# DeltaNet decay rows: spread over the partitions through DRAM in place of float matmuls

## The chip, the cores and the metric

The program runs on the 8 cores of one Trainium2 chip, the same instructions on each, with the batch split among them: a core has one prompt sequence of 2048 tokens and 16 sample sequences of 4 tokens. Five engines of a core run their own instruction streams and wait for each other by semaphores: TensorE (PE, with its weight loads shown apart as PEld), VectorE (DVE), ScalarE (ACT), GpSimd (POOL) and SyncE (SP). POOL and SP also issue the transfers, which 16 DMA engines carry out. The metric is the device time of the slowest core in microseconds, as a median over runs. The reader can take times within one profile to 0.01 us, and should remember that matmuls are pipelined, so that 16 of them of 0.27 us each can take 2.0 us together.

## The reference

One layer of a hybrid decoder: a norm, one input projection for three branches (HGRN2, gated DeltaNet, cross-attention), a gated merge, and an FFN. The change lies in the DeltaNet branch. Cut to that:

```
def gdn_chunked(q, k, v, beta, g, s0):        # g = log of the decay, per token and head
    ...
    G = jnp.cumsum(gc, axis=-1)                # running sum of g inside a chunk
    L = jnp.exp(jnp.where(tri, G[..., :, None] - G[..., None, :], -jnp.inf))
    M = jnp.where(strict, jnp.einsum('bhtd,bhsd->bhts', kb, kc) * L, 0.0)
    ...                                        # triangular solve with I + M
    Aqk = jnp.where(tri, jnp.einsum('bhtd,bhsd->bhts', qc, kc) * L, 0.0)
    o = (jnp.einsum('bhtd,bhdv->bhtv', qc * jnp.exp(G)[..., None], S)
         + jnp.einsum('bhts,bhsv->bhtv', Aqk, v_new))
    S = (jnp.exp(GC)[..., None] * S
         + jnp.einsum('bhsd,bhsv->bhdv', kc * jnp.exp(GC - G)[..., None], v_new))
```

G is needed in two layouts: per token on the partitions (one number per token and head), and as rows of 128 or 256 tokens that stand alike on all 128 partitions, since the difference G_t - G_s needs both, and q is held with the head dimension on the partitions, so that exp(G) must be there on each of them.

## The kernel before

The program is one block of five hand-written streams. DeltaNet comes first (some 480 us of the span), then HGRN2 with attention, the merge, the output projection and the FFN. In DeltaNet the prompt is cut into 8 groups of 256 tokens (two chunks of 128, one after the other in the recurrence), and a ninth group holds the 64 sample tokens. Each group passes through steps with a letter: B (gate projections, softplus, the scan that makes the row sums `GT`, 4 heads on 4 partitions), A (q, k, v projections and convolution), G (the decay matrix), P (the products k k and q k), L (the triangular inverse by doubling, 6 levels), R (the recurrence). Up to three groups are in flight: while group j is in L and R, group j+1 is in B, A, G and P.

The order of the instructions on every engine comes from a table of planned times (`GTIMES`, with lags per engine in `GLAGS`): all steps are sorted by their planned time and written out in that order (`gdn_order`, `gdn_all`). It sets the order alone; at run time each instruction waits for its semaphores, in its place in its engine's stream. An engine whose next instruction waits does nothing of what stands behind it.

The steps that the change touches:

- DVE, step B: a scan writes `GT` (tile gGT, 4 partitions x 256, float32).
- PE, step G: six small float32 transposes bring GT and two companions onto the token partitions (tile gtok). Then for each chunk and head a float32 product of a 4x128 selection matrix (`gsel`) with GT puts row h of GT on all 128 partitions, in PSUM: four products per chunk, called Gbc here. The profile shows each float32 product as two rows, so 16 per group.
- DVE, step G: copies gtok to SBUF, then subtracts it from the spread rows: tile gD (D1 in the code), one instruction per chunk.
- ACT, step G: takes exp of the spread rows out of PSUM into `eGbc` (tile geGbc), one instruction per chunk; later exp of gD.
- POOL, step G: adds a mask to gD, then issues six transfers that turn FFN weights to bf16 in DRAM (w_ffn_in_h, w_ffn_out_h), and later multiplies gD by another mask into gT. In step P it adds the identity to gNT; in A it copies three columns of gcext.
- eGbc is read by POOL (gqhT) and by DVE (geGl) about 30 us after it is made.

PE's PSUM banks are given out by the planned times as well (`bank`, `gdn_bank_end`).

Of the kernel before, what the change touches and what calls it, by code (L numbers as in the profile page):

```python
# [205 lines left out]
def bc_free(t_ap, n):  # L206
    ap = [list(x) for x in t_ap.ap]
    if len(ap) >= 2 and ap[-1][1] == 1:
        ap = ap[:-1]
    return AP(t_ap.tensor, t_ap.offset, ap + [[0, n]])  # L210
# [38 lines left out]
def make_level_masks():  # L249
# [64 lines left out]
    "A": (-75.0, -68.1, -63.8, -59.4, -54.0, -49.8, -45.4, -42.8, -40.0, -35.9, -29.7, -26.7, -25.5),  # L314
    "P": (-14.3, -12.4, -10.3, -1.1),
    "B": (-97.5, -81.9),
    "N": (-6.4, -1.6, 3.1, 6.5, 8.5),
    "N_at": -114.0,
    "N_pitch": 5.4,
# [12 lines left out]
def build_program():  # L332
# [42 lines left out]

    w_ffn_in_h = nc.dram_tensor("w_ffn_in_h", [22, 128, 8, 2, 128], BF16, kind="Internal").ap()
    w_ffn_out_h = nc.dram_tensor("w_ffn_out_h", [22, 128, D], BF16, kind="Internal").ap()

    y_prompt = dout("y_prompt", [SEQ, D])
    y_sample = dout("y_sample", [NS * TS, D])  # L380
# [17 lines left out]
    def sig(name, step=1):  # L398
        s = Sig(nc, name, step)
        sigs.append(s)  # L400
        return s
# [270 lines left out]
    g_pool = sig("gdn_pool")  # L672
    c_in = sig("ffn_in_cast", 16)
    c_out = sig("ffn_out_cast", 16)
    g_wz = sig("gdn_z_weights_loaded", 16)
    g_ba = sig("gdn_gate_weights_loaded", 16)
    g_crow = sig("gdn_conv_rows_loaded", 16)
# [11 lines left out]
    def heads(ps, rows, TT):  # L689
        return ps[0:rows, :].rearrange("p (h t) -> p h t", h=4)[:, :, 0:TT]  # L690
# [3 lines left out]

    def gdn_order():
        steps = []
        for stream in "LRGAPB":
            for j in range(len(GW)):
                for s, t in enumerate(GTIMES[stream]):
                    steps.append((GTIMES["period"] * j + t, len(steps), (stream, j, s)))  # L700
        for ti in range(NX.ntiles):
            for s, t in enumerate(GTIMES["N"]):
                at = GTIMES["N_at"] + GTIMES["N_pitch"] * ti if ti < 2 else GTIMES["N2_at"] + GTIMES["N2_pitch"] * (ti - 2)
                steps.append((at + t, len(steps), ("N", ti, s)))
        for s, t in enumerate(GTIMES["C"]):
            steps.append((t, len(steps), ("C", 0, s)))
        return steps
# [18 lines left out]
    def gdn_bank_end(key):  # L726
        name, j, rest = key[0], key[1], key[2:]
        if name == "x":
            at = ("dve", "N", 4)
            j = rest[0]  # L730
        elif name in ("T", "P"):
            at = ("dve" if name == "T" and rest[1] == 1 else "act", "L", 2 + 3 * (rest[0] - 1) + rest[1])
        elif name == "V":
            at = ("dve", "L", 1 + 3 * (rest[0] - 1))
        elif name == "vn":
            at = ("act", "R", 1 + 2 * rest[0])
        elif name == "zs":
            at = ("dve", "R", 1 + rest[0] if j < 8 else 1)
        elif name == "S":
            at = ("dve", "R", 2 + 2 * rest[0])  # L740
        elif name == "cx":
            at = ("act", "A", rest[0])
        elif name == "cact":
            at = ("dve", "A", 3 + rest[0])
        elif name == "ql":
            at = ("act", "A", 9 + rest[0])
        else:
            at = {"aexp": ("act", "B", 0), "tok": ("dve", "G", 0), "eGbc": ("act", "G", 0), 
                  "NT": ("dve", "P", 0), "Aqk": ("dve", "P", 1), "khat": ("dve", "P", 2), "vbt": ("dve", "P", 3),
                  "T0": ("dve", "L", 0), "nw": ("act", "R", 0), "ln2": ("act", "R", 5), "t1": ("dve", "R", 6)}[name]  # L750
        engine, stream, s = at
        return GAT[stream, j, s] + glate(engine, stream, s)


    def pe_gdn(e):
# [28 lines left out]
        def st_g(j):  # L784
            (tok0, W, TT, cs, is_s) = GW[j]
            ps = bank(g_dve, "tok", j)
            e.wait_ge(k_cst, "cst")
            e.wait_ge(g_dve, "GmT", j)
            for c in cs:
                ts = slice(c * TT, (c + 1) * TT)  # L790
                e.tr(ps[0:TT, 12 * c:12 * c + 4], GT[0:4, ts], C("ident", 4)[:, 0:4])
                e.tr(ps[0:TT, 12 * c + 4:12 * c + 8], GmT[0:4, ts], C("ident", 4)[:, 0:4])
                m = e.tr(ps[0:TT, 12 * c + 8:12 * c + 12], gab[0:4, 0, ts], C("ident", 4)[:, 0:4])
            m.then_inc(*g_pe.up("tok", j))
            for c in cs:
                ps = bank(g_act, "eGbc", j, c)
                for h in range(4):
                    m = e.mm(ps[:, h * 128:h * 128 + TT], gsel[:, h * 128:(h + 1) * 128], GT[:, c * TT:(c + 1) * TT])
                m.then_inc(*g_pe.up("Gbc", j, c))
            yield  # L800

        def st_a(j):
# [196 lines left out]
    def act_gdn(e):  # L999
# [13 lines left out]
        def st_g(j):  # L1013
            (tok0, W, TT, cs, is_s) = GW[j]
            e.wait_ge(g_dve, "tok", j)
            if j > 0:
                e.wait_ge(g_dve, "khat", j - 1, GW[j - 1][3][-1])
            e.act(etok[0:TT, 0:len(cs), :], tok[0:TT, 0:len(cs), 0:8], AF.Exp).then_inc(*g_act.up("etok", j))
            if j > 0:
                e.wait_ge(g_pool, "qh", j - 1)  # L1020
                e.wait_ge(g_dve, "eGl", j - 1)
            for c in cs:
                e.wait_ge(g_pe, "Gbc", j, c)
                e.wait_ge(g_dve, "D1a", j, c)
                e.act(eGbc[:, :, c * TT:(c + 1) * TT], heads(PS[gbk["eGbc", j, c]], 128, TT), AF.Exp).then_inc(*g_act.up("eGbc", j, c))
            yield
            for c in cs:
                e.wait_ge(g_pool, "D1", j, c)
                e.act(D1[c][0:TT, :, 0:TT], D1[c][0:TT, :, 0:TT], AF.Exp).then_inc(*g_act.up("D1", j, c))
            yield  # L1030
            yield
# [145 lines left out]
    def dve_gdn(e):  # L1177
        def st_b(j):
            (tok0, W, TT, cs, is_s) = GW[j]
            e.wait_ge(g_act, "aexp", j)  # L1180
            e.ts(gab[:, :, 0:W], gab[:, :, 0:W], 1e38, None, ALU.min).then_inc(*g_dve.up("cap", j))
            yield
            e.wait_ge(g_dve, "nA")
            e.wait_ge(g_act, "aln", j)
            e.ts(gab[:, 1, 0:W], gab[:, 1, 0:W], gnA[:, 0:1], None, ALU.mult).then_inc(*g_dve.up("gT", j))
            scanm = C("scan4")[0:4, 0:W] if is_s else C("scan128")[0:4, 0:W]
            if j > 0:
                e.wait_ge(g_pe, "Gbc", j - 1, GW[j - 1][3][-1])
            e.wait_ge(g_dve, "gT", j)
            e.scan(GT[:, 0:W], scanm, gab[:, 1, 0:W], 0.0, ALU.mult, ALU.add).then_inc(*g_dve.up("GT", j))  # L1190
            e.wait_ge(g_dve, "GT", j)
            e.tt(gab[:, 0, 0:W], GT[:, 0:W], gab[:, 0, 0:W], ALU.add).then_inc(*g_dve.up("GB", j))
            if is_s:
                gcv = AP(GT, 3, [[WG, 4], [4, NS], [0, 4]])
                r = lambda t: t[:, 0:64].rearrange("p (i t) -> p i t", i=NS)
            else:
                gcv = AP(GT, 127, [[WG, 4], [128, 2], [0, 128]])
                r = lambda t: t[:, 0:W].rearrange("p (c t) -> p c t", c=2)
            e.wait_ge(g_dve, "GB", j)
            e.tt(r(GmT), gcv, r(gab[:, 0, :]), ALU.subtract).then_inc(*g_dve.up("GmT", j))  # L1200
            yield

        def st_g(j):
            (tok0, W, TT, cs, is_s) = GW[j]
            n = len(cs)
            e.wait_ge(g_pe, "tok", j)
            if j > 0:
                e.wait_ge(g_act, "etok", j - 1)
                e.wait_ge(g_dve, "D1a", j - 1, GW[j - 1][3][-1])
            e.copy(tok[0:TT, 0:n, :], PS[gbk["tok", j]][0:TT, 0:12 * n].rearrange("p (c k) -> p c k", c=n)).then_inc(*g_dve.up("tok", j))  # L1210
            e.wait_ge(g_dve, "tok", j)
            for c in cs:
                e.wait_ge(g_pe, "Gbc", j, c)
                if j > 0:
                    e.wait_ge(g_dve, "Aqk", j - 1, GW[j - 1][3][-1])
                    e.wait_ge(g_pool, "T1", j - 1, GW[j - 1][3][-1])
                e.tt(D1[c][0:TT, :, 0:TT], heads(PS[gbk["eGbc", j, c]], TT, TT), bc_free(tok[0:TT, c, 8:12], TT), ALU.subtract).then_inc(*g_dve.up("D1a", j, c))
            yield

        def st_a(j):  # L1220
# [161 lines left out]
    def pool_gdn(e):  # L1382
        e.dma(wba[:, :, :], w_ba).then_inc(*g_ba.up("ba"))
        for g in range(3):
            for i in range(4):
                e.dma(wqkv[:, g, 2 * i:2 * i + 2, :], w_gd[:, g, 2 * i:2 * i + 2, :]).then_inc(*wa_ld[g].up("gdn", i))
        pool_masks(e)
        def st_g(j):
            (tok0, W, TT, cs, is_s) = GW[j]
            negm = C("negB_s", 64) if is_s else C("negG_p")  # L1390
# [103 lines left out]
                    e.dma(whg[:, k, :], w_hg[:, k, :]).then_inc(*wb_ld[k].up("hgrn"))  # L1494
            yield

        gdn_all(e, "pool", {"L": st_l, "R": st_r, "G": st_g, "A": st_a, "P": st_p})


    def sp_gdn(e):  # L1500
# [1480 lines left out]
```

## Time and profile before

| | |
|---|---|
| median of 3 runs | 1682.13 us (1678.29 to 1908.11) |
| the profiled execution | 1679.41 us, its slowest core's span 1677.9 us |
| spans of the 8 cores | 1665.1 to 1677.9 us |
| mean granted TensorE clock of the cores | 0.929 to 0.939 |
| PE busy over the span | 1483.0 us, 88% |
| DVE, ACT, POOL busy | 821.3, 724.5, 532.3 us (49%, 43%, 32%) |
| PE's share of the chain that ended last | 74% |

The page gives busy time by engine for the whole program, which is an average over stages with different limits: the FFN behind DeltaNet is almost all matmul. What a change in DeltaNet is worth has to be read in DeltaNet's own stretch, from the chain of waits and the timelines of the engines there. "PEclk" is the clock that TensorE was granted, as a share of full speed; 0.50 is the lower of its two levels (1.2 GHz), 1.00 the upper (2.4 GHz).

### The profile page before, as it was taken

Reading aid. Unit: us, or ns where it says so; the run is one execution under the profiler, and the core shown is the slowest. Engines: PE = TensorE matmul, PEld = TensorE weight load, DVE = VectorE, ACT = ScalarE, POOL = GpSimd, SP = SyncE. Lnnn points to the kernel's source line nnn. Section 1 sums busy time; section 2 is a strip of 40 time slices with the busy share of each in tenths; the row PEclk is TensorE's granted clock in tenths of the full one; section 3 lists DMA queues with packets and bytes.
Section 4 is the critical chain, followed back from the end, with each engine's and each line's share of the span. In section 5 each row is a group of like instructions: output and inputs, shape, how many; then the busy total and the mean of one; then the engine's idle time right before and its main releaser. Section 6 shows DMA issues by size and latency. Waiting matters only on the chain.

```text
span 1677.9 us, 28141 instructions; the slowest of 8 cores (1665.1 to 1677.9 us)
## 1 busy us (share of the span) xinstructions
PE 1483.0 (88%) x11550; PEld 928.9 (55%) x11550; DVE 821.3 (49%) x1327; ACT 724.5 (43%) x1408; POOL 532.3 (32%) x564
## 2 busy tenths in 40 slices
PE   4668888889848888888879999999999999999996
PEld 3557777778636666676644444445444444444542
DVE  4657677666723777756542222237631432323421
ACT  2665766676743555666642222236311212112221
POOL 4323343434352423221213333347521112112102
PEclk9788999899868987898889999999999999999998
DMA  8463223333196525431481121024561442432311
GB/s 168 110 115 39 45 39 58 58 58 58 30 172 137 157 76 144 97 57 26 76 179 29 32 45 26 7 58 139 192 227 74 147 142 75 151 113 100 130 61 44
DMA packets 43424, 154.89 MB, mean 92 GB/s; under 512 B 6044, under 2 KB 7264, under 8 KB 42208
## 3 DMA queue, kind: packets, MB, share of 16 engines
q0 software_dynamic: 29840, 106.28, 29.2%
q1 hardware_dynamic: 13456, 46.82, 8.3%
q8 instruction: 91, 1.49, 0.4%
q14 instruction: 37, 0.30, 0.1%
HBM read 187.17 MB, written 36.33 MB: 133 GB/s over the span
## 4 chain that ended last, share of the span: by engine, by line
PE 74%; DVE 11%; ACT 9%; DMA 4%; issue 2%; POOL 1%; POOLq 0%; DVEq 0%; ACTq 0%; SPq 0%
PE psum L106 71%; PE psum L111 3%; ACT glnv L116 2%; ACT L116 2%; DMA wkv<-w_mem_kv 1%; DMA xt<-x_prompt 1%; ACT mP L116 1%; DVE hS L121 1%; DVE hth L158 1%; ACT hln L116 1%; DVE gknT L121 1%; DVE gqnT L133 1%; DVE gVb L121 1%; DMA new_gdn_p<-gS 1%; DVE gTn L138 1%
## 5 line engine op out<-in xcount | busy, mean ns | idle before, releaser
L106 PE MATMUL psum<-hnT,wfi 128*128 128x512 bf16 (+1 forms) x1760 | 315.5, 342 | 1.0 <-DVE hnT L121 0.9
L106 PEld LDWEIGHTS psum<-hnT,wfi 128*128 128x128 bf16 x1760 | 147.7, 98 | 167.0 <-issue 1.6
L106 PE MATMUL psum<-xnT,wgate 128*128 128x512 bf16 (+1 forms) x960 | 190.8, 343 | 0.0
L116 ACT ACTIVATE fth<-psum 128x512 f32<-128x512 f32 x110 | 57.5, 523 | 233.2 <-PE psum L106 229.8
L116 ACT ACTIVATE mgth<-psum 128x512 f32<-128x512 f32 (+1 forms) x120 | 62.1, 523 | 196.2 <-DVE mgterm L133 116.5
L133 DVE SCALAR_TENSOR_TENSOR fs<-fth,psum 128x512 f32<-128x512 f32 x110 | 65.4, 594 | 141.3 <-ACT fth L116 140.4
L106 PEld LDWEIGHTS psum<-xnT,wgate 128*128 128x128 bf16 x960 | 82.9, 98 | 92.2 <-issue 1.6
L106 PE MATMUL psum<-wfoa,actT 128*128 128x512 bf16 (+1 forms) x578 | 130.3, 379 | 0.0
L101 POOL DMA_DIRECT2D wfi<-w_ffn_in_h x88 | 47.1, 535 | 230.9 <-PE psum L106 226.7
L106 PE MATMUL psum<-xnT,wqkv 128*128 128x256 bf16 (+1 forms) x864 | 105.7, 281 | 0.9 <-DVE gkhat L121 0.6
L133 DVE SCALAR_TENSOR_TENSOR mgterm<-mgth,psum 128x512 f32<-128x512 f32 (+1 forms) x80 | 47.5, 594 | 110.8 <-PE psum L106 94.5
L106 PE MATMUL psum<-xnT,whg 128*128 128x256 bf16 (+1 forms) x864 | 101.5, 277 | 0.0
L133 DVE SCALAR_TENSOR_TENSOR fyt<-psum,fstat,gpf 128x1024 f32<-128x1024 f32 (+1 forms) x17 | 21.8, 1283 | 149.0 <-ACT fstat L116 149.0
L106 PEld LDWEIGHTS psum<-wfoa,actT 128*128 128x128 bf16 (+1 forms) x578 | 56.9, 99 | 67.7 <-issue 0.4
L106 PEld LDWEIGHTS psum<-xnT,wqkv 128*128 128x128 bf16 x864 | 82.1, 105 | 14.0 <-DVE gkhat L121 0.8
L121 POOL TENSOR_TENSOR fyt<-fyt,hall 128x1024 f32<-128x1024 f32 (+1 forms) x17 | 39.8, 2343 | 151.2 <-DVE fyt L133 151.2
L106 PEld LDWEIGHTS psum<-xnT,whg 128*128 128x128 bf16 x864 | 81.0, 104 | 11.9 <-issue 0.6
L116 ACT ACT_TABLE_LOAD x59 | 75.7, 1283 | 12.4 <-DVE fstat L143 6.7
L121 POOL TENSOR_TENSOR mgacc<-mgacc,mgterm 128x512 f32<-128x512 f32 (+1 forms) x40 | 43.0, 1075 | 113.0 <-DVE mgterm L133 113.0
L133 DVE SCALAR_TENSOR_TENSOR actT<-fs,psum 128x512 bf16<-128x512 f32 x110 | 65.4, 594 | 25.9 <-PE psum L106 22.3
L116 ACT ACTIVATE fjunk<-psum 128x1024 bf16<-128x1024 f32 (+1 forms) x17 | 17.4, 1024 | 138.7 <-PE psum L106 138.7
L121 DVE TENSOR_TENSOR gVb<-psum,lmk 128x512 bf16<-128x512 f32 (+1 forms) x97 | 62.2, 676 | 1.3 <-PE psum L106 0.7
(329 smaller groups left out, 2906.5 us busy)
## 6 DMA issues: line engine op xcount, KB each, us to landing
wfi<-w_ffn_in_h POOLq DMA_DIRECT2D x88, 512.0 KB, 3.9
w_ffn_in_h<-w_ffn_in POOLq DMA_DIRECT2D x22, 512.0 KB, 13.5
xt<-x_prompt SPq DMA_DIRECT2D x16, 512.0 KB, 4.9
oxt<-x_prompt SPq DMA_DIRECT2D x16, 512.0 KB, 3.8
y_prompt<-fyt SPq DMA_DIRECT2D x16, 512.0 KB, 2.6
wgate<-w_in_gates POOLq DMA_DIRECT2D x8, 768.0 KB, 6.7
w_ffn_out_h<-w_ffn_out POOLq DMA_DIRECT2D x22, 256.0 KB, 14.7
wfoa<-w_ffn_out_h POOLq DMA_DIRECT2D x17, 256.0 KB, 4.0
```

What stands on the lines that cost most here:

```text
L101: return self.h.dma_start(out=out, in_=in_)
L106: return self.go(self.h.matmul(out, lhsT=lhsT, rhs=rhs, start=start, stop=stop))
L111: return self.go(self.h.transpose(out=out, in_=in_, identity=ident))
L116: return self.go(self.h.activation(out=out, in_=in_, func=func, **kw))
L121: return self.go(self.h.tensor_tensor(out=out, in0=in0, in1=in1, op=op))
L133: return self.go(self.h.scalar_tensor_tensor(out=out, in0=in0, scalar=scalar, in1=in1, op0=op0, op1=op1))
L138: return self.go(self.h.tensor_copy(out=out, in_=in_))
L158: return self.go(self.h.tensor_tensor_scan(out=out, data0=d0, data1=d1, initial=init, op0=op0, op1=op1))
```

## The change

The Gbc products and their PSUM banks go. A new stream E on POOL has two steps: the first writes the four rows of GT to a DRAM tensor `decay_h`; the second waits for that, and for the last readers of eGbc of the group before, and reads the four rows back onto all 128 partitions of eGbc (a source with step 0 over the partitions). DVE subtracts from eGbc in SBUF instead of from PSUM; ACT then takes exp in place, in one instruction for both chunks instead of two. The scan of the next group waits for the write of GT to DRAM and for the transposes instead of for Gbc.

```
+    "E": (-78.0, -72.0),
...
+    decay_h = nc.dram_tensor("decay_h", [9, 4, 256], F32, kind="Internal").ap()
...
             m.then_inc(*g_pe.up("tok", j))
-            for c in cs:
-                ps = bank(g_act, "eGbc", j, c)
-                for h in range(4):
-                    m = e.mm(ps[:, h * 128:h * 128 + TT], gsel[:, h * 128:(h + 1) * 128], GT[:, c * TT:(c + 1) * TT])
-                m.then_inc(*g_pe.up("Gbc", j, c))
...
-            for c in cs:
-                e.wait_ge(g_pe, "Gbc", j, c)
-                e.wait_ge(g_dve, "D1a", j, c)
-                e.act(eGbc[:, :, c * TT:(c + 1) * TT], heads(PS[gbk["eGbc", j, c]], 128, TT), AF.Exp).then_inc(*g_act.up("eGbc", j, c))
+            e.wait_ge(g_dri, j)
+            e.wait_ge(g_dve, "D1a", j, cs[-1])
+            e.act(eGbc[:, :, 0:W], eGbc[:, :, 0:W], AF.Exp).then_inc(*g_act.up("eGbc", j, cs[-1]))
...
             if j > 0:
-                e.wait_ge(g_pe, "Gbc", j - 1, GW[j - 1][3][-1])
+                e.wait_ge(g_dro, j - 1)
+                e.wait_ge(g_pe, "tok", j - 1)
...
-                e.wait_ge(g_pe, "Gbc", j, c)
+                e.wait_ge(g_dri, j)
...
-                e.tt(D1[c][0:TT, :, 0:TT], heads(PS[gbk["eGbc", j, c]], TT, TT), bc_free(tok[0:TT, c, 8:12], TT), ALU.subtract).then_inc(*g_dve.up("D1a", j, c))
+                e.tt(D1[c][0:TT, :, 0:TT], eGbc[0:TT, :, c * TT:(c + 1) * TT], bc_free(tok[0:TT, c, 8:12], TT), ALU.subtract).then_inc(*g_dve.up("D1a", j, c))
...
+        def st_e(j):
+            (tok0, W, TT, cs, is_s) = GW[j]
+            e.wait_ge(g_dve, "GT", j)
+            e.dma(decay_h[j, :, 0:W], GT[:, 0:W]).then_inc(*g_dro.up(j))
+            yield
+            e.wait_ge(g_dro, j)
+            if j > 0:
+                e.wait_ge(g_pool, "qh", j - 1)
+                e.wait_ge(g_dve, "eGl", j - 1)
+            e.dma(eGbc[:, :, 0:W], AP(decay_h.tensor, decay_h[j].offset, [[0, 128], [256, 4], [1, W]])).then_inc(*g_dri.up(j))
+            yield
```

Where the pieces come to stand is seen in the order of the instructions, before (-) and after (+). PE, step G of a middle group (gGT and gGmT are the row sums and their companion, cst the constants with the selection matrix, gTn and gNT tiles of the triangular inverse of the group ahead):

```order
 L111 MATMUL psum<-cst_43,gGmT_121 128x4
 L111 MATMUL psum<-cst_43,gab_119 128x4
-L106 MATMUL psum<-gGT_120,cst_43 128x128 x8
 L106 MATMUL psum<-gTn_0_25_67,gNT_0_39_81 128x128 x4
 L106 MATMUL psum<-gTn_1_26_68,gNT_1_40_82 128x128 x4
```

The eight products go and nothing takes their place; the first level of the inverse follows the transposes at once.

POOL, a middle group: the end of step P of one group and the start of step G of the next (gNT is the matrix of the inverse, ogdnT the branch's output, gD the decay matrix):

```order
 L121 TENSOR_TENSOR gNT_0_41_83<-gNT_0_41_83,identbf_45 128x512
 L121 TENSOR_TENSOR gNT_1_42_84<-gNT_1_42_84,identbf_45 128x512
-L138 COPY gcext_88<-gcext_88 128x12x3
+L101 DMA decay_h<-gGT_120 4x256
+L138 COPY gcext_88<-gcext_88 128x12x3
+L101 DMA geGbc_115<-decay_h 128x1024
 L121 TENSOR_TENSOR ogdnT_50<-glnv_90_132,gzsg_118 128x4x128 x2
 L121 TENSOR_TENSOR gD_0_21_63<-gD_0_21_63,cst_43 128x512
```

The write stands behind the two identity additions, the read behind one short copy; the output product ogdnT and the mask addition come behind the read, and so behind its wait for the write.

POOL at the start of the program (wqkv are the q, k, v weights, lmk the masks of the inverse, gcext the convolution's input):

```order
 L101 DMA wqkv_54<-w_in_gdn 128x1024 x12
 L101 DMA lmk_44<-lmasks 128x1024
+L101 DMA decay_h<-gGT_120 4x256
 L143 MEMSET gcext_88 128x3108
+L101 DMA geGbc_115<-decay_h 128x1024
 L121 TENSOR_TENSOR gD_0_21_63<-gD_0_21_63,cst_43 128x512
 L121 TENSOR_TENSOR gD_1_22_64<-gD_1_22_64,cst_43 128x512
```

The first write is issued behind thirteen weight transfers on POOL's queue, and the clearing of gcext now stands behind POOL's wait for the first GT.

## Rows read from the trace of the kernel before

**Rows 1.** Chain that ended last, in order of time: start us, us, what.
```profile
32.16 6.56 DVE gdgw L121
38.92 1.30 DVE gD L121 x2
...
149.26 21.93 PE psum L106 x220
...
197.29 21.93 PE psum L106 x220
...
388.92 21.92 PE psum L106 x220
...
476.43 8.90 DMA new_gdn_p<-gS
```

**Rows 2.** Timeline of PE: start us, us, line, operation, tiles, count.
```profile
188.30 0.61 PE L111 MATMUL psum<-identbf,gvTb 128*128 128x128 bf16 x8
...
196.76 0.22 PE L111 MATMUL psum<-cst,gGT 4*128 4x4 f32 x1
...
197.15 2.03 PE L106 MATMUL psum<-gGT,cst 4*128 4x128 f32 x16
...
199.57 3.51 PE L106 MATMUL psum<-xnT,wqkv 128*128 128x256 bf16 x16
...
206.05 0.39 PE L106 MATMUL psum<-gVb,gPT 128*128 128x128 bf16 x4
...
206.95 1.91 PE L106 MATMUL psum<-xnT,wqkv 128*128 128x256 bf16 x16
```

**Rows 3.** Stretches: us, busy PE PEld DVE ACT POOL, PEclk, DMA share, GB/s.
```profile
152.00:155.00 3.00, 3.00 (x16) 2.13 (x14) 1.67 (x3) 0.65 (x2) 3.00 (x5) 0.50 0.00 0
...
191.00:194.00 3.00, 3.00 (x34) 2.74 (x32) 3.00 (x6) 1.57 (x3) 1.65 (x2) 1.00 0.03 5
...
197.10:199.40 2.30, 2.30 (x25) 2.18 (x24) 1.06 (x3) 1.79 (x5) 0.31 (x1) 1.00 0.00 0
...
435.20:438.20 3.00, 2.91 (x39) 2.83 (x39) 1.83 (x5) 2.05 (x7) 2.05 (x4) 0.50 0.74 120
```

**Rows 4.** Timelines of POOL, DVE and ACT around the same step G.
```profile
187.04 2.26 POOL L121 TENSOR_TENSOR gNT<-gNT,identbf 128x512 bf16<-128x512 bf16 x2 [5.76 <-DVE gNT L121]
...
201.52 0.54 POOL L101 DMA_DIRECT2D w_ffn_in_h<-w_ffn_in  x1
...
197.32 0.18 DVE L138 COPY gtok<-psum 128x24 f32<-128x24 f32 x1 [0.87 <-PE psum L111]
...
199.22 0.69 DVE L121 TENSOR_TENSOR gD<-psum,gtok 128x512 f32<-128x512 f32 x1 [0.20 <-PE psum L106]
199.82 1.28 DVE L121 TENSOR_TENSOR gVb<-psum,lmk 128x512 bf16<-128x512 f32 x2
...
199.94 0.60 ACT L116 ACTIVATE geGbc<-psum 128x512 f32<-128x512 f32 x1 [0.30 <-DVE gD L121]
203.11 0.60 ACT L116 ACTIVATE gcext<-psum 128x512 bf16<-128x512 f32 x1 [2.58 <-PE psum L106]
...
222.32 1.06 ACT L116 ACTIVATE glnv<-glnv 128x1024 f32<-128x1024 f32 x1
```

**Rows 5.** DMA issues: out<-in queue op xcount, KB each, median us to landing.
```profile
y_prompt<-fyt SPq DMA_DIRECT2D x16, 512.0 KB, 2.6
...
lmk<-lmasks POOLq DMA_DIRECT2D x1, 256.0 KB, 23.0
...
gpm<-g_post_mix SPq DMA_DIRECT2D x1, 512.0 KB, 5.0
gpf<-g_post_ffn SPq DMA_DIRECT2D x1, 512.0 KB, 6.3
...
new_gdn_p<-gS SPq DMA_DIRECT2D x1, 256.0 KB, 8.9
```

**Rows 6.** Timeline of POOL at the start: the last weight transfer of DeltaNet.
```profile
15.13 0.71 POOL L101 DMA_DIRECT2D lmk<-lmasks  x1
```

More of the change, by code:

```diff
@@ L674, in build_program @@
     c_out = sig("ffn_out_cast", 16)
+    g_dro = sig("gdn_decay_rows_out", 16)
+    g_dri = sig("gdn_decay_rows_spread", 16)
     g_wz = sig("gdn_z_weights_loaded", 16)
@@ L696, in gdn_order @@
         steps = []
-        for stream in "LRGAPB":
+        for stream in "LRGAPBE":
             for j in range(len(GW)):
@@ L747, in gdn_bank_end @@
         else:
-            at = {"aexp": ("act", "B", 0), "tok": ("dve", "G", 0), "eGbc": ("act", "G", 0),
+            at = {"aexp": ("act", "B", 0), "tok": ("dve", "G", 0),
                   "NT": ("dve", "P", 0), "Aqk": ("dve", "P", 1), "khat": ("dve", "P", 2), "vbt": ("dve", "P", 3),
@@ L1387, in pool_gdn @@
         pool_masks(e)
+        def st_e(j):
+            (tok0, W, TT, cs, is_s) = GW[j]
+            e.wait_ge(g_dve, "GT", j)
+            e.dma(decay_h[j, :, 0:W], GT[:, 0:W]).then_inc(*g_dro.up(j))
+            yield
+            e.wait_ge(g_dro, j)
[3 more added lines that the diff above has]
+            e.dma(eGbc[:, :, 0:W], AP(decay_h.tensor, decay_h[j].offset, [[0, 128], [256, 4], [1, W]])).then_inc(*g_dri.up(j))
+            yield
         def st_g(j):
@@ L1495, in st_l @@
             yield
-        gdn_all(e, "pool", {"L": st_l, "R": st_r, "G": st_g, "A": st_a, "P": st_p})
+        gdn_all(e, "pool", {"L": st_l, "R": st_r, "G": st_g, "A": st_a, "P": st_p, "E": st_e})
     def sp_gdn(e):
```

## The prediction, made blind

> **What bounds the kernel now.** I read the page first: PE is busy 88% of the span, but that mean is made by the matmul stages behind DeltaNet, so for this change I went to the chain of waits. In DeltaNet it repeats group by group [rows 1]: a stretch of 220 matmul records that PE runs without a gap (21.93 us), then some 26 us in which ACT, DVE and PE wait for each other. The stretch starts at 149.26, 197.29 and so on to 388.92, six of them, so a group takes (388.92 - 149.26) / 5 = 47.9 us. Behind the last group the chain goes on through the store of DeltaNet's state, from 476.43 [rows 1], which can start only when DeltaNet has ended. So I let every microsecond won or lost there reach the end of the program.
>
> The second view is PE's timeline [rows 2]. The Gbc products of a group run from 197.15 to 199.11, at the head of the 220: they are on the chain. The third is the busy time by stretch [rows 3]. From 197.10 to 199.40, under Gbc, PE is busy throughout at a granted clock of 1.00. Right behind it the clock falls to 0.50 for some 3 us, with PE still busy. The same fall follows Gbc in all six middle groups and in the sample group: seven such stretches, the first at 152, the last at 435.20 [rows 3]. Its cost stands in PE's rows: sixteen wqkv products take 3.51 us in it and 1.91 us a little later [rows 2].
>
> The fourth view is the timelines of POOL, DVE and ACT [rows 4], for the question when the spread rows must be there.
>
> **The change, part by part.** All sums are against the profiled execution, 1679.41 us (span 1677.9). The median of the runs is 1682.13, 2.7 us more; I give the time on the profiled execution's footing.
>
> *Gbc goes.* Sixteen records, 1.96 us per group from their start to that of the next product behind them (2.03 with its overlap) [rows 2]. Nothing but PE's own work ends the time there, so in groups 2 to 7 it is 6 x 1.96 = 11.8 us, and about 1.0 in the sample group, whose rows are half as long.
>
> *The fall of the clock behind it.* 3.51 - 1.91 = 1.6 us per group. Ends: nothing (the falls stay) to 7 x 1.6 = 11.2 us (all go). I take that they go: the fall stands at the same place behind Gbc in all seven groups, while PE's busy share before it is 1.00 [rows 3], so idle time is no explanation, and Gbc (products on 4 of 128 rows, in float32) is what sets these 2 us apart from the work around them. What PE does just ahead stays, six small float32 transposes from 196.76 to 197.15 [rows 2], 0.4 us.
>
> *The transfers in a middle group.* In the frame of [rows 4], the write is issued when POOL has ended the two identity additions, at 189.30 (GT is scanned ahead of the gNT product that POOL waited for, so it is ready). Write: 2.6 us by the store y_prompt, 8.9 by new_gdn_p [rows 5]; I take 2.6, since the DMA engines are idle here as they are not at new_gdn_p, and our 4 KB is less than either's. Issue and read: gpm and gpf are the same shape, one row of 4 KB onto 128 partitions, and landed in 5.0 and 6.3 us [rows 5]. Round trip 7.6 to 8.9 us, so the rows land at 196.9 to 198.2. The DMA share is 0.03 and 0.00 then [rows 3]; the weight conversions, issued from 201.52 [rows 4], come after.
>
> *When they are needed.* The subtraction can start when gtok is copied, at 197.50; before, its second half ended at 199.91 [rows 4]. With rows at 196.9 to 198.2 and 1.3 us of subtraction it ends at 198.8 to 199.5: no later than now. ACT's exp in place on 1024 elements costs 1.06 (the row at 222.32) against two of 0.60, the second ending at 200.54 [rows 4]; it ends at 199.9 to 200.6. The next things are gcext on ACT, which waited 2.58 us for PE until 203.11, and the products of gVb on PE at 206.05, whose input was ready at 201.10 [rows 2, 4]. PE now comes 3.56 us earlier to both. ACT, which ends exp at 200.6 at the latest, comes to gcext about 1 us behind PE (203.11 - 3.56 = 199.55), but PE does not read that copy at once. DVE sets the limit: gVb must be done at 206.05 - 3.56 = 202.5, and takes 1.28 us behind 1.3 of subtraction. So the rows may land up to 199.9, a round trip of 10.6 us, before PE loses anything; beyond, each microsecond costs one per group.
>
> *POOL* issues 18 transfers of 0.5 us [rows 4]. It waits about 2 us for each write, and behind that wait stand ogdnT, whose readers come in the next group's recurrence, and the mask addition, which waits for the subtraction in any case. POOL is busy 1.65 of the 3 us from 191 and 0.31 of 2.3 under Gbc [rows 3], so nothing. *DVE's subtraction* reads SBUF instead of PSUM, *two PSUM banks* per group fall free: both taken as nothing, PE having work in front of every bank. *4.5 MB of reads* lie in idle DMA time.
>
> *The first group.* Here the cover is missing. GT is scanned ahead of gdgw on DVE, so it is ready by 32.2 [rows 1]; the write queues behind lmk, issued at 15.13 with a landing 23.0 us later, at 38.1 [rows 5, 6]. The read then lands at 38.1 + 5.0 to 6.3, so at 43.1 to 44.4 at the earliest, and gD, on the chain at 38.92 [rows 1], starts 4.2 to 5.5 us later, with the x norm behind it on DVE and ACT. I take 5. The clearing of gcext, now behind POOL's wait for GT, holds ACT's first copies up, but DVE is in gdgw until 38.7 then [rows 1]: inside the 5. In group 1, x loads still share the DMA: rows up to 1.4 us late against Gbc's 1.96, taken as even.
>
> Sum: -11.8 - 1.0 - 11.2 + 5 = -19.0, so 1679.4 - 19.0 = **1660 us**, 1.2% faster. With start and round trip at their bounds, and one or two falls staying, 1653 to 1668.
>
> **The rule that speaks against it.** Above, the trace has the falls behind Gbc with PE busy 1.00, and eight transposes at 188.30 [rows 2] with no fall behind them (clock 1.00 at 191 to 194 [rows 3]). The Trainium skill, TensorE: Matmul & The Clock Gate, says in Part 1 that the clock follows how busy the array has lately been, and in Part 4 that transposes do not count as busy in the same way. By that rule the transposes, which stay, may be the cause, and the falls would stay too. The trace agrees with it only in part, so it is a rival and not the forecast. The same skill, DMA: Bandwidth & Descriptors (Anatomy of one DMA), puts 2.0 us of fixed cost on a POOL transfer and warns that the receipt of a write to HBM can be surprisingly slow; an estimate from its figures is 2.0 + 3.2 = 5.2 us for both, less than from the rows, and the warning would raise the third rival's chance.
>
> **The rivals.**
> 1. *Only the products go* (0.24): the clock falls at the same place for another reason, as the six float32 transposes that stay. For: they stand directly ahead of Gbc, and bf16 ones tell nothing of float32. Against: 0.4 us against 2. Time: 1679.4 - 12.8 + 5 = 1672.
> 2. *More clock than forecast* (0.10): a shorter group may keep the clock up elsewhere too, in the gappy half, and the first group may hide its delay. Nothing in the rows forces either. Five us of start and six more falls at 1.6: 1645.
> 3. *The round trip is late* (0.10), the side of slower. DVE, in order, would stand at the subtraction with gVb behind it, and ACT at exp with gcext and the convolution behind it. It decides from a round trip of 10.6 us on, and the whole gain is gone at about 13. For: the store new_gdn_p took 8.9 us [rows 5], with other transfers in flight, and all eight cores send theirs at like times; no row shows a write of 4 rows from POOL. With 8.9 + 6.3 = 15.2 us it is 4.6 late in groups 1 to 8 (37 us) and the first group starts 5 + 5.9 later: 1679.4 - 24.0 + 37 + 10.9 = 1703. Against: the DMA is idle here.
>
> **How the numbers follow.** The forecast has 0.56. Its own range and that of the first rival run from 1653 to 1676 and hold 0.8 less their misses; to hold 8 in 10 I go towards the second rival at the bottom and a part-late round trip (11.4 us, 0.8 late in eight groups, 1667; 12.3 us with the clock unchanged, 1685) at the top: 1647 to 1685. A gain of over 2% is below 1646 (0.10, the second rival's better half and some of the forecast's tail), a loss of over 2% above 1713 (0.04, a round trip worse than the third rival's), so 0.86 is within 2%, which is about what a measurement of this kernel can tell from no change.
>
> **What would show it.** In the profile after: no gGT products in PE's timeline, the group's period at 44.3 us (46.0 if rival 1 holds, more than 47.9 if rival 3); PEclk 1.00 behind the transposes of step G; DVE's gD released by gtok or by geGbc's transfer within 1 us of it; geGbc landing 5 to 6.3 us after its issue, decay_h about 2.6; the first gD at 43 to 45 us. Wrong it would be if the period is shorter but DeltaNet ends no earlier, or if gD waits for geGbc by more than 2 us in the middle groups.

## The result

The changed kernel takes 1667.37 us in the median (1666.76 to 1668.61), the kernel before 1682.54 us beside it: a ratio of 0.9922, 95% interval 0.991 to 0.9934, so 0.8% faster. The forecast was 1660 us, 0.4% below that, with a range of 1647 to 1685. The comparisons here leave out executions in which the cores of one die were granted a lower clock than the others. Between the two profiled executions the difference is 1679.41 - 1668.61 = 10.8 us, between the medians 15.2; the forecast was 19.0.

The page of the changed kernel, busy time by engine and then the chain's shares:

```profile
PE 1461.1 (88%) x11414; PEld 909.4 (55%) x11414; DVE 821.5 (49%) x1327; ACT 721.4 (43%) x1400; POOL 546.9 (33%) x582
...
PE 70%; DVE 12%; ACT 9%; DMA 6%; issue 2%; POOL 1%; POOLq 0%; DVEq 0%; ACTq 0%; SPq 0%
```

PE has 21.9 us less to do, and its share of the chain is 70% instead of 74%. Where, the chain of waits says (start us, us, what; to be laid beside [rows 1]):

```profile
29.20 0.69 DVE gGT L158
...
30.45 7.70 DMA decay_h<-gGT
...
38.68 5.15 DMA geGbc<-decay_h
43.86 1.31 DVE gD L121 x2
...
85.42 1.65 DMA decay_h<-gGT
...
87.68 6.27 DMA geGbc<-decay_h
93.97 1.31 DVE gD L121 x2
...
101.66 24.36 DMA xt<-x_prompt
...
156.87 18.37 PE psum L106 x204
...
201.22 18.37 PE psum L106 x204
...
378.62 18.40 PE psum L106 x204
...
461.14 9.11 DMA new_gdn_p<-gS
```

Three things are to be seen. The gapless stretch of PE is 18.37 us with 204 records instead of 21.93 with 220, and the period is (378.62 - 156.87) / 5 = 44.35 us instead of 47.9. The first group's transfers, 7.70 and 5.15 us, stand on the chain, and gD starts at 43.86 instead of 38.92. And in group 1 the read is on the chain too (6.27 us). From group 2 on no transfer of the rows is there. The timeline of POOL, DVE and PE around a middle step G:

```profile
193.31 0.56 POOL L101 DMA_DIRECT2D decay_h<-gGT  x1
195.56 0.57 POOL L101 DMA_DIRECT2D geGbc<-decay_h  x1 [1.44 <-DVE gVb L121]
201.26 0.18 DVE L138 COPY gtok<-psum 128x24 f32<-128x24 f32 x1 [0.76 <-PE psum L111]
201.55 1.29 DVE L121 TENSOR_TENSOR gD<-geGbc,gtok 128x512 f32<-128x512 f32 x2
201.61 1.91 PE L106 MATMUL psum<-xnT,wqkv 128*128 128x256 bf16 x16
```

DVE's gD waits for gtok and not for the rows, and the sixteen wqkv products behind step G take 1.91 us where they took 3.51 [rows 2]. The stretch view (us, busy PE PEld DVE ACT POOL, PEclk, DMA share, GB/s) has the clock at 1.00 there, where [rows 3] had 0.50:

```profile
201.60:204.60 3.00, 3.00 (x35) 2.72 (x32) 2.44 (x4) 2.58 (x6) 2.28 (x2) 1.00 0.00 0
```

The landings (KB each, median us), against the forecast's 2.6 and 5.0 to 6.3:

```profile
geGbc<-decay_h POOLq DMA_DIRECT2D x8, 512.0 KB, 4.3
decay_h<-gGT POOLq DMA_DIRECT2D x8, 4.0 KB, 1.6
```

**The mean of the eight cores.** The slowest core is another one in each execution, so I also read five marks on all eight cores, one profiled execution per kernel: when DVE copies gtok in groups 1 and 2, the period (from group 2's copy to group 7's, over 5), when the store of DeltaNet's state is issued, and the span. Means, us:

| kernel | group 1 | group 2 | period | DeltaNet's end | span |
|---|---|---|---|---|---|
| before | 87.7 | 147.9 | 47.6 | 471.1 | 1672.5 |
| changed | 93.2 | 154.4 | 44.5 | 458.1 | 1659.4 |
| p_f32_4rows | 92.8 | 153.7 | 47.6 | 478.4 | 1679.1 |
| p_bf16_4rows | 93.7 | 155.8 | 47.7 | 479.5 | 1681.9 |
| p_f32_128rows | 93.1 | 153.1 | 46.2 | 467.5 | 1669.6 |
| p_bf16_128rows | 92.8 | 154.2 | 46.3 | 468.8 | 1669.0 |
| b_rows_on_128 | 87.8 | 148.4 | 46.3 | 462.1 | 1663.6 |
| s_group0_products | 87.7 | 148.8 | 44.4 | 453.1 | 1652.5 |
| s_groups01_products | 87.7 | 148.1 | 44.5 | 453.1 | 1652.4 |
| s_write_by_sync | 90.7 | 152.2 | 44.5 | 456.7 | 1655.8 |
| s_clear_first | 91.9 | 152.0 | 44.4 | 456.3 | 1657.7 |
| h_one_hop | 92.5 | 153.1 | 45.6 | 466.0 | 1666.1 |
| h_two_hops | 92.4 | 153.2 | 46.3 | 471.9 | 1672.3 |
| h_three_hops | 92.4 | 152.9 | 48.9 | 489.6 | 1693.2 |

Behind DeltaNet the cores take 1201.4 us in the mean before and after alike; single cores take from 1196.7 to 1207.8 before, 1197.0 to 1206.0 after. So the gain in DeltaNet, 13.0 us, reaches the end whole (13.1), as the prediction assumed; what lies between 10.8 and 15.2 is which core happened to be slow behind it.

### The profile page after: what moved, and what is told of

Same layout as the page of the kernel before. It is cut to its first block, busy times and chain, and to the rows that moved or that the text cites. A ratio compares the mean times of both kernels' runs of the same rounds, so it can differ in the third digit from the quotient of the medians.

```text
span 1667.1 us, 27902 instructions; the slowest of 8 cores (1651.8 to 1667.1 us)
## 1 busy us (share of the span) xinstructions
PE 1461.1 (88%) x11414; PEld 909.4 (55%) x11414; DVE 821.5 (49%) x1327; ACT 721.4 (43%) x1400; POOL 546.9 (33%) x582
## 4 chain that ended last, share of the span: by engine, by line
PE 70%; DVE 12%; ACT 9%; DMA 6%; issue 2%; POOL 1%; POOLq 0%; DVEq 0%; ACTq 0%; SPq 0%
PE psum L106 67%; PE psum L111 2%; ACT glnv L116 2%; ACT L116 2%; DMA wkv<-w_mem_kv 2%; DMA xt<-x_prompt 1%; DVE hS L121 1%; ACT mP L116 1%; DVE gVb L121 1%; DMA geGbc<-decay_h 1%; DVE hth L158 1%; ACT hln L116 1%; DVE gknT L121 1%; DVE gTn L138 1%; DVE gNT L121 1%
## 5 line engine op out<-in xcount | busy, mean ns | idle before, releaser
L116 ACT ACTIVATE mgth<-psum 128x512 f32<-128x512 f32 (+1 forms) x120 | 62.1, 522 | 196.2 <-DVE mgterm L133 116.5
L106 PE MATMUL psum<-xnT,wqkv 128*128 128x256 bf16 (+1 forms) x864 | 98.0, 268 | 1.0 <-DVE gkhat L121 0.6
L106 PEld LDWEIGHTS psum<-xnT,wqkv 128*128 128x128 bf16 x864 | 77.8, 99 | 10.9 <-DVE gkhat L121 0.8
```

Source lines behind the costliest of these rows:

```text
L106: return self.go(self.h.matmul(out, lhsT=lhsT, rhs=rhs, start=start, stop=stop))
L116: return self.go(self.h.activation(out=out, in_=in_, func=func, **kw))
```

## Experiments

### Which part of Gbc makes the clock fall

The theory is the prediction's: the products themselves, on 4 of 128 rows in float32, call the fall up. In the changed kernel I put PE work of the same length back behind step G's transposes, in groups 2 to 8, into PSUM banks that nobody reads; the rows still come through DRAM. Four kinds of product, two by two; each kernel has one of the four lines:

```
             m.then_inc(*g_pe.up("tok", j))
+            if j >= 2:
+                for c in cs:
+                    ps = bank(g_pe, "Gbc", j, c)
+                    # p_f32_4rows: h in 0..3
+                    e.mm(ps[:, 128h:128h+TT], gsel[:, 128h:128h+128], GT[:, c*TT:(c+1)*TT])
+                    # p_f32_128rows
+                    e.mm(ps[:, 128h:128h+TT], C("ident"), C("ident")[:, 0:TT])
+                    # p_bf16_4rows: h in 0..4-c
+                    e.mm(ps, ones_bf[0:4, :], wqkv[0:4, 0, 4c+h, :])
+                    # p_bf16_128rows
+                    e.mm(ps, ones_bf, wqkv[:, 0, 4c+h, :])
```

> The changed kernel with the old float32 products (4 rows) put back behind step G's transposes in groups 2 to 8, into spare banks, results unused; the rows still come through DRAM. My theory (the products themselves call up the clock's fall): the granted clock falls to 0.50 behind them again, the group's period goes from 44.4 to 47.6-47.9 us, and the time from 1667 to 1686-1691 us. Rival (the falls came from the old kernel's waits around step G, not from the products): only the products' 1.96 us come back, period 46.3, no falls there, 1680 us.

> The same place and the same PE time (nine bf16 products of 512 columns, about 1.9 us), but bf16, on 4 rows. If few rows make the fall: clock 0.50 behind them, period 47.6-47.9, 1686-1691 us. If float32 makes it: clock stays 1.00 there, period 46.3, about 1680 us.

> The same eight float32 products of 128 columns, but on all 128 rows (identity times identity). If float32 makes the fall: period 47.6-47.9, 1686-1691 us. If few rows make it: clock stays 1.00 behind them, period 46.3, 1680 us.

> Nine bf16 products of 512 columns on all 128 rows, about 1.9 us. If the kind of product matters at all: no fall behind them, period 46.3, about 1680 us. If any 2 us more of PE work at this place bring the fall back, whatever they are: period 47.6-47.9, 1686-1691 us.

Measured, as ratios to the kernel before with their intervals: float32 on 4 rows 1.0042 (1.0027 to 1.0057; 1689.08 us), bf16 on 4 rows 1.0033 (1.0019 to 1.0048; 1688.22 us), float32 on 128 rows 0.9985 (0.9975 to 0.9995; 1678.30 us), bf16 on 128 rows 0.998 (0.997 to 0.999; 1678.11 us). In the order of that list: PE's timeline of a middle group on each kernel's slowest core, the added products and the wqkv products that follow, and the stretch behind them (columns as above, PEclk third from the right).

```profile
203.35 2.03 PE L106 MATMUL psum<-gGT,cst 4*128 4x128 f32 x16
205.76 2.98 PE L106 MATMUL psum<-xnT,wqkv 128*128 128x256 bf16 x16
...
205.80:208.80 3.00, 3.00 (x21) 2.25 (x19) 1.23 (x2) 0.41 (x2) 3.00 (x5) 0.60 0.00 0
```

```profile
203.34 2.10 PE L106 MATMUL psum<-wqkv,onesbf 4*128 4x512 bf16 x9
205.83 3.58 PE L106 MATMUL psum<-xnT,wqkv 128*128 128x256 bf16 x16
...
205.80:208.80 3.00, 3.00 (x19) 2.14 (x17) 1.29 (x2) 0.39 (x1) 3.00 (x5) 0.51 0.00 0
```

```profile
202.32 2.05 PE L106 MATMUL psum<-cst 128*128 128x128 f32 x16
204.66 1.91 PE L106 MATMUL psum<-xnT,wqkv 128*128 128x256 bf16 x16
...
204.60:207.60 3.00, 3.00 (x34) 2.72 (x32) 1.29 (x2) 1.48 (x3) 3.00 (x5) 1.00 0.00 0
```

```profile
203.22 2.12 PE L106 MATMUL psum<-wqkv,onesbf 128*128 128x512 bf16 x9
205.62 1.91 PE L106 MATMUL psum<-xnT,wqkv 128*128 128x256 bf16 x16
...
205.60:208.60 3.00, 3.00 (x35) 2.71 (x33) 1.28 (x2) 1.41 (x3) 3.00 (x5) 1.00 0.00 0
```

The products last alike, 2.03 to 2.12 us, with PE busy throughout. Behind those on 4 rows the clock falls to 0.50 (0.60 and 0.51 as means of the 3 us) and the wqkv products take 2.98 and 3.58 us; behind those on 128 rows it stays 1.00 and they take 1.91, in float32 and bf16 alike. On all eight cores, in groups 2 to 7, the fall stands behind 41 of the 48 groups' products on 4 rows in float32 and 39 of 48 in bf16, and behind none of the 48 on 128 rows in either type. So it is the 4 rows; the type has no part in it. My theory named both and was half right.

The chain's gapless stretch then splits the gain: 21.93 us with the float32 products on 4 rows, 20.25 with those on 128, 18.37 without. The fall costs 21.93 - 20.25 = 1.68 us a group and the products 20.25 - 18.37 = 1.88.

The test on the old kernel itself, without any transfer:

```
-    GT = A.new("gGT", [4, WG], F32)
+    GT = A.new("gGT", [128, WG], F32)
...
-    gsel = C("sel4", 4)
+    gsel = C("sel4")
...
+            e.memset(GT[:, :], 0.0)            # once; the scan then writes rows 0 to 3
```

> The kernel before, with one thing changed: its float32 products run on 128 rows (the row sums stand on 4 partitions, the other 124 hold zeros, the selection matrix is zero there too), same count and time. If the few rows call up the clock's fall: no fall behind the products, period 46.3 instead of 47.6 us, 7 falls less, about 1672 us instead of 1681. If rows of zeros count as no work (the identity products of the run before were mostly zeros as well, so I doubt it) or the transfers themselves removed the falls: falls stay, 1681 us.

Measured: 1671.87 us, ratio 0.9948 (0.9934 to 0.9963), period 46.3. PE's timeline and the stretch behind the products:

```profile
195.53 2.05 PE L106 MATMUL psum<-gGT,cst 128*128 128x128 f32 x16
197.87 1.91 PE L106 MATMUL psum<-xnT,wqkv 128*128 128x256 bf16 x16
...
197.80:200.80 3.00, 3.00 (x35) 2.72 (x33) 1.71 (x3) 1.82 (x4) 3.00 (x4) 1.00 0.00 0
```

No fall, with 124 of the 128 rows zero, and none in the 48 groups of the eight cores. This change of a few lines has 8 of the 15 us that the transfers brought, and costs nothing at the start.

### What the start costs, and why

Eight of the executions in the table have one and the same start, up to group 2 (the changed kernel, the four with added products, the three with hops). In their mean group 1 stands at 92.9 and group 2 at 153.8: 5.2 and 5.9 us later than before. Four kernels ask why. The first two give group 0, or groups 0 and 1, their rows by the old products:

```
+    OLD = (0,)                 # s_groups01_products: (0, 1)
...
+            if j in OLD:       # PE: the products; POOL: no transfers; ACT, DVE: read PSUM
```

> Group 0 gets its rows by the old float32 products, groups 1 to 8 through DRAM. My theory: the loss ahead of group 2 (6.5 us in the mean of the cores) is nearly all the first group's transfer behind the weight loads; gD is back at 38-40 us, group 2's gtok copy at 149 instead of 154.4 in the mean, the time 1661-1662 instead of 1667 us. Rival (group 1 loses it, its read shares the DMA with x loads): group 2 at 152-153, 1665 us.

> Groups 0 and 1 by the old products, 2 to 8 through DRAM. My theory: about 1 us beyond the kernel with group 0 alone (group 1 took 61.2 us instead of 60.2): group 2 at 148, 1660-1661 us. Rival (group 1's late read is what counts): another 3 us, 1658-1660. If group 1's products bring a clock fall of their own that costs what the late read does: no difference to group 0 alone.

Measured: 1659.92 us, ratio 0.9882 (0.9865 to 0.9899), and 1662.99 us, ratio 0.9896 (0.9877 to 0.9916). With group 0 on products, group 2 stands at 148.8, 5.0 us earlier: the theory's side. With group 1 as well it is 148.1, but DeltaNet ends at 453.1 in both, and the intervals overlap: nothing won, a little less than I expected.

The other two keep the transfers. One lets SyncE issue group 0's, on its own queue; the other moves the clearing of gcext ahead of POOL's first wait:

```
# s_write_by_sync: in SyncE's list of x loads, ahead of the sixth
+            e.wait_ge(g_dve, "GT", 0)
+            e.dma(decay_h[0, :, 0:WG], GT[:, 0:WG])
+            e.wait_ge(g_dro0, 0)
+            e.dma(eGbc[:, :, 0:WG], AP(decay_h.tensor, ...))
# s_clear_first
         pool_masks(e)
+        e.memset(cext[:, :, :], 0.0).then_inc(*g_pool.up("cs", 0))
         def st_e(j):
```

> Group 0's write and read are issued by SyncE, on its own queue, where only x loads stand; POOL no longer waits in group 0. If POOL's queue (the weights ahead of it) is the cause: the write lands in 2-3 us instead of 7.7, gD at 39-41 instead of 43.9, group 2 at 150, 1663 us. If the DMA engines, busy with weights, are the cause whichever queue is used: the write still takes over 5 us, gD at 42-44, 1666-1667 us.

> The clearing of gcext stands ahead of POOL's wait for the first row sums, as in the kernel before; the transfers stay. If the late rows set the start: gD still at 43-44, group 2 at 154, no change (1667 us). If the late clearing, which holds ACT's first copies until 33.7 and runs beside DVE's gwcv (3.0 us), sets part of it: 1 to 3 us less, 1664-1666 us.

Measured: ratios 0.9885 (0.9861 to 0.9909) and 0.9906 (0.9882 to 0.993). The chain of the one on SyncE's queue, then of the one with the early clearing:

```profile
31.61 5.02 DMA decay_h<-gGT
36.69 5.24 DMA geGbc<-decay_h
```

```profile
31.67 6.66 DMA decay_h<-gGT
...
38.86 4.07 DMA geGbc<-decay_h
42.95 1.30 DVE gD L121 x2
```

Neither theory has it alone. At group 1, ahead of a long x load, the loss is 92.9 - 87.7 = 5.2 us. The early clearing takes 1.0 of it back (91.9, where the eight executions lie between 92.4 and 93.7; the times alone, whose intervals overlap with the changed kernel's, don't show it), another queue 1.2 more (90.7), and 3.0 stay. On POOL's queue the write does wait for the weights: in the changed kernel it lands 0.15 to 0.19 us behind lmk on every core, at 38.2 to 39.1 us. But on SyncE's queue, with x loads alone ahead, it still took 5.02 us, against 1.6 in the median of all groups. Those x loads had landed at 30.7 to 32.4 us and the write was issued at 31.2 to 31.6; on all cores the read followed only at 36.3 to 37.1, while lmk landed at 37.2 to 38.9. So the queue behind the weights is the smaller part; the larger is that transfers are slow while the weights are being loaded, on either queue. Why the late clearing costs shows in the changed kernel's timelines of POOL and DVE:

```profile
30.95 2.71 POOL L143 MEMSET gcext<- 128x3108 bf16 x1
30.70 3.00 DVE L127 TENSOR_SCALAR gwcv<-vec 128x48 f32<-128x48 f32 x1
```

gwcv, 0.17 us in the kernel before and 0.17 to 0.24 with the early clearing, takes 3.00 beside the late one, and ACT's first copy into gcext starts 4.5 us behind the scan (mean of the cores) instead of at once.

From group 1's mark to group 2's, the eleven kernels with group 1 by transfers take 60.0 to 62.1 us, 60.9 in the mean; the three with it by products take 60.2 to 60.6. So group 1 loses about 0.5 us, less than the x load in that stretch scatters (24.36 us on the chain above, 22.38 in s_group0_products).

### How late the rows may be

The prediction said that a middle group's round trip may take 10.6 us before PE loses anything. Here POOL sends the rows through further DRAM tensors, in groups 2 to 8, and waits for each copy:

```
             e.wait_ge(g_dro, j)
+            if j > 1:
+                for i in range(N):             # N = 1, 2, 3
+                    e.dma(decay_x[i][j, :, 0:W], rows[j, :, 0:W]).then_inc(*g_drx.up(j, i))
+                    e.wait_ge(g_drx, j, i)
+                    rows = decay_x[i]
```

> The changed kernel with one more copy DRAM to DRAM between write and read in groups 2 to 8, waited for by POOL: about 2.2 us more, round trip 8.7 instead of 6.5 us. By the prediction's limit (10.6 us before PE loses anything): period stays 44.4, 1667-1669 us. Rival (there is no slack, or POOL's longer wait holds its other work up): 2.2 us per group, 1680-1683 us.

> Two more copies: round trip about 10.9 us, just past the limit of 10.6: period 44.4-44.8, 1668-1672 us. Rival (no slack): 4.4 us per group, 1695-1698 us.

> Three more copies: round trip about 13.1 us, 2.5 past the limit: period 46.9, 1683-1686 us, the whole gain over the kernel before gone, as the prediction's third rival says. If ACT and POOL have more slack than I saw: period under 45.5, under 1676 us. Rival (no slack): 6.6 us per group, 1710 us.

Measured: ratios 0.9974 (0.9964 to 0.9985; 1675.26 us), 1.0008 (0.9994 to 1.0021; 1681.18 us) and 1.0149 (1.0114 to 1.0184; 1704.87 us). All three are slower than I expected, the last one by 20 us.

With two and three hops gD waits for the rows. From the write's issue to gD it is 11.84 and 14.39 us (mean of 40 groups, five on each core), and the period is 1.8 and 4.5 us longer than the changed kernel's: 2.7 us of period for 2.55 of trip. If each microsecond beyond the limit costs about one, the trip may take 11.84 - 1.8 = 10.0 or 14.39 - 4.5 = 9.9 us before the wait for the rows costs anything: near the 10.6 of the prediction, which was 0.6 us too generous.

One hop is the surprise. The rows land 9.0 us behind the write's issue (mean of the same 40 groups; 6.8 in the changed kernel), gD on the core shown doesn't wait for them, and still the period is 1.1 us longer. The chain of that kernel, and then POOL's and DVE's timelines in the same group:

```profile
242.72 0.66 DVE gvbt L138 x2
243.38 2.38 DVE gPT L121
245.76 0.34 DVE gTn L121
...
247.01 3.02 PE psum L106 x28
```

```profile
242.96 2.50 POOL L121 TENSOR_TENSOR ogdnT<-glnv,gzsg 128x512 bf16<-128x512 f32 x2
243.31 2.45 DVE L121 TENSOR_TENSOR gPT<-gNT,lmk 128x512 bf16<-128x512 bf16 x1
```

POOL's longer wait has pushed ogdnT, which stands behind it, to where DVE makes gPT; gPT takes 2.45 us instead of 0.40, and PE waits for it. With two and three hops ogdnT comes later still, and no gPT is stretched. In the changed kernel the same two stand side by side without touching:

```profile
240.47 2.50 POOL L121 TENSOR_TENSOR ogdnT<-glnv,gzsg 128x512 bf16<-128x512 f32 x2
243.25 0.40 DVE L121 TENSOR_TENSOR gPT<-gNT,lmk 128x512 bf16<-128x512 bf16 x1
```

ogdnT ends at 242.97, 0.28 us ahead of gPT. In the last such group of that core they did overlap, and gPT took 1.25; so they did ahead of group 7 on all eight cores and ahead of group 5 on three, where gPT took 1.16 to 1.84. The Trainium skill, SBUF — State Buffer (SBUF: two separate sides), says that a GpSimd instruction and a VectorE one with two SBUF inputs contend for one pair of ports, which one of them holds for its whole length. The trace agrees: gPT, with two inputs in SBUF, ends 0.30 us behind ogdnT's end (245.76 against 245.46), which is less than the 0.40 that it takes alone, and DVE's gkbg and gkhat, with one of their inputs in PSUM, take 0.67 us each both beside ogdnT and without it.

## Why the prediction was right, and where not

*The bound.* Right: what DeltaNet wins comes out at the end (13.0 and 13.1 us in the means).

*Products and falls.* On the chain the two terms were 1.96 + 1.6 = 3.56 us a group; the stretch went from 21.93 to 18.37, which is 3.56, and the period is 44.35 against 44.3. Split by the experiments it is 1.88 and 1.68. Rival 1 (the falls stay) is out: with the transposes still there, none of the 48 middle groups (six on each core) shows a fall at step G in the changed kernel. The rule of the Trainium skill set against the change, TensorE: Matmul & The Clock Gate, Part 4 (transposes don't count as busy in the same way), does not decide here: the transposes stay and the clock stays at 1.00.

*The step that failed* is the count in "7 x 1.6" and "about 1.0 in the sample group". It was read from the slowest core alone. On all eight cores of the kernel before, 39 of the 48 middle groups have the fall behind Gbc: all six on cores 1 and 2, four or five on the others. So from group 2's mark to group 7's the profiled core's forecast was 17.8 us (5 x 3.56), and the mean of the cores won 15.5. The last prompt group won 3.7, as forecast. The sample group was to win 2.6 and won 0.3 (39.0 to 38.7 us from its mark to DeltaNet's end). Before, four cores have a fall right behind Gbc there and three of them a later one; in the changed kernel core 0 still has one right behind step G (420.3 to 423.7 us), though the products are gone, and five cores have later ones (447.6 to 451.0 us on core 0). Together that is 4.5 us less than forecast in the mean of the cores, 19.5 instead of 24.0. On the profiled cores, from group 2 to the end of DeltaNet, it was 327.2 - 304.3 = 22.9: there the count was nearly right, as it was read from a core that has every fall, and the 8.2 us between 19.0 and 10.8 are 1.1 of this, 2.6 at the start (below) and 4.5 behind DeltaNet (1201.5 us on the core before, 1206.0 on the one after, both inside the cores' range).

*The first group.* 5 us forecast, 5.2 measured at group 1; on the profiled core the write landed at 38.15, where the queue behind lmk had put it at 38.1, and gD started at 43.86, inside 43.1 to 44.4. But the sum was right in part by luck: the clearing was put "inside the 5", and is 1.0 us of its own; leaving the queue, which the sum rested on, gives back only some 1.2; most is the slow transfer itself.

*Group 1*, "taken as even", lost some 0.5 us in the mean. On the profiled cores the first two groups together lost 7.6 us (gtok of group 2 at 156.9 instead of 149.3), where 5 were forecast; 1.8 of it is the x load on the chain, 24.36 us instead of 22.52.

*The middle round trip.* The mechanism was right, the sizes too high: 1.6 instead of 2.6 us for the write, 4.3 instead of 5.0 to 6.3 for the read, and the rows land 6.8 us behind the write's issue (mean of 40 groups) and not 7.6 to 8.9. The Trainium skill, DMA: Bandwidth & Descriptors (Anatomy of one DMA), puts 2.0 us of fixed cost on such a transfer and warns of a slow receipt of writes to HBM; the write of 4 KB took 1.6 in all in the median, less than that cost, and the measurement decides; it took 7.7 in the first group.

*POOL, "nothing"*: a second step that failed, though it cost little here: in the middle group shown the two instructions miss each other by 0.28 us, and in eleven groups of the eight cores they don't. The prediction looked at who reads ogdnT and not at what runs on DVE while ogdnT runs. So its limit ("a round trip of 10.6 us, before PE loses anything") doesn't hold: with one hop, at 9.0 us, the longer wait on POOL cost 1.1 us a group.

*Rival 3* did not come. Its place holds, as the trip of the hops shows, but its price was too low: the whole gain is gone at 11.84 us (ratio 1.0008) and not at about 13, and for 14.4 us in groups 2 to 8 its own sum gives 1679.4 - 24.0 + 5 + 7 x 3.8 = 1687 us, where 1705 was measured.

Between the forecast (19.0) and the means of the two profiled executions (13.0) lie 6.0 us: 4.5 by that count, and 1.5 in the first two groups (6.5 instead of 5). The medians, which are of the slowest core, miss by 3.8; that the slowest cores before were among those with every fall would fit, but isn't shown. What decides which core has a fall in which group, and why the falls in the second half of a group last 3.5 us in some groups and 7 in others, in both kernels, stays open.

The lowest time here has the changed kernel with group 0's rows by products: 1659.92 us, 0.9882 of the time before, against 0.9922 for the change alone; their intervals don't touch. The variant with SyncE's queue (0.9885) can't be told from it.

## What to carry to other kernels

When a short stretch of PE work is followed by a fall of the clock though PE was busy throughout, look at how many rows its products use, and try them on 128 rows with zeros before building a way around them. A transfer that is hidden in the steady state can be paid in full at the start, where loads are under way, as the 5.2 us here: keep the old route for the first piece. Before calling a wait on POOL free, look at what it pushes back, and which instructions of DVE will run beside that.

## What the hardware showed unexpectedly

- Behind 2 us of products on 4 rows, bf16 or float32, the granted clock fell from 1.00 to 0.50 (2.4 to 1.2 GHz) in 39 to 41 of 48 groups; behind 2 us on 128 rows it stayed at 1.00 in all 48, also where 124 of the rows were zero.
- A write of 4 KB to DRAM landed in 1.6 us, a copy of it DRAM to DRAM in 1.8, and the read of it onto 128 partitions in 4.3; the same write took 7.7, 6.7 and 5.0 us while weights were being loaded, the last on a queue that held none of them.
- DVE's gPT took 0.40 us alone and 2.45 beside two POOL instructions of 2.50 us together; gwcv 0.17 alone and 3.00 beside a POOL memset of 2.71.
